# Stick-breaking attention: products widened to the full array with zero blocks, one copy moved to ScalarE, ScalarE's round reordered

**Trace summary.** How to read it: one execution, slowest core, us unless ns; L and a number is a source line. 1 busy time by engine, 2 the same in 40 slices (tenths; PEclk the granted TensorE clock), 3 DMA queues, 4 the chain that set the end, 5 groups by cost and what they waited for, 6 DMA issues and landing times. The chain is left out here.

```text
span 2820.5 us, 40435 instructions
## 1 busy us (share of the span) xinstructions
PE 2594.1 (92%) x13520; PEld 2084.8 (74%) x13521; DVE 1812.0 (64%) x2583; ACT 1489.3 (53%) x1956; POOL 322.0 (11%) x324
## 2 busy tenths in 40 slices
PE   6999899995989989679999999999999999999993
PEld 5888644434878668377978888789889888988882
DVE  3231377755330432677888887887888697788884
ACT  4111355443321432356676776776776676767774
POOL 0000023320000000211111021112111111211110
PEclk9999799986999999589999999999999999999997
DMA  4111000002520032278898898988898898889894
GB/s 157 60 45 45 1 0 1 1 1 84 185 88 32 1 107 98 65 265 280 255 296 272 294 312 255 315 291 260 275 335 255 253 310 261 247 272 340 279 334 166
DMA packets 362309, 521.31 MB, mean 185 GB/s; under 512 B 13569, under 2 KB 306433, under 8 KB 362210
## 3 DMA queue, kind: packets, MB, share of 16 engines
q1 hardware_dynamic: 351058, 481.36, 51.5%
q0 software_dynamic: 11184, 39.07, 5.8%
HBM read 483.29 MB, written 37.10 MB: 184 GB/s over the span
## 5 line engine op out<-in xcount | busy, mean ns | idle before, releaser
L1519 ACT CAST first_w_hi<-w_raw 128x2048 fp32r<-128x2048 f32 x256 | 518.7, 2049 | 51.0 <-PE ps L1920 51.0
L1882 PE MATMUL ps<-e_x_parts,first_w_hi 128*128 128x320 f32 x1824 | 475.4, 347 | 0.0
L1882 PEld LDWEIGHTS ps<-e_x_parts,first_w_hi 128*128 128x128 f32 x1824 | 343.6, 188 | 0.2
L1525 DVE TENSOR_TENSOR e_more_lo<-w_raw,first_w_hi 128x2048 fp32r<-128x2048 f32 x130 | 297.0, 2285 | 0.0
L1525 DVE TENSOR_TENSOR e_more_lo<-e_more_raw,e_more_hi 128x2048 fp32r<-128x2048 f32 x129 | 294.4, 2283 | 1.3 <-ACT e_more_hi L1519 1.3
L1525 DVE TENSOR_TENSOR first_w_lo<-w_raw,first_w_hi 128x2048 fp32r<-128x2048 f32 x128 | 292.5, 2286 | 0.0
L1880 PE MATMUL ps<-e_x_parts,first_w_lo 128*128 128x160 f32 x1216 | 290.7, 239 | 1.2 <-DVE e_x_parts L1550 1.2
L1880 PE MATMUL ps<-e_x_parts,e_more_lo 128*128 128x160 f32 x1216 | 288.1, 237 | 0.0
L1519 ACT CAST e_more_hi<-e_more_raw 128x2048 fp32r<-128x2048 f32 x130 | 255.1, 1972 | 61.4 <-PE ps L1920 53.4
L1880 PEld LDWEIGHTS ps<-e_x_parts,first_w_lo 128*128 128x128 f32 x1216 | 233.5, 192 | 1.6 <-issue 1.6
L1880 PEld LDWEIGHTS ps<-e_x_parts,e_more_lo 128*128 128x128 f32 x1216 | 232.1, 191 | 0.0
(11 more groups left out here) (335 smaller groups left out, 5724.0 us busy)
## 6 DMA issues: line engine op xcount, KB each, us to landing
w_raw<-in_w_gate_up_dram SPq DMA_DIRECT2D x196, 1024.0 KB, 5.9
e_more_raw<-in_w_gate_up_dram SPq DMA_DIRECT2D x66, 1024.0 KB, 5.3
w_raw<-in_w_down_dram SPq DMA_DIRECT2D x64, 1024.0 KB, 6.0
e_more_raw<-in_w_down_dram SPq DMA_DIRECT2D x64, 1024.0 KB, 7.2
w_raw<-in_w_in_dram SPq DMA_DIRECT2D x12, 1024.0 KB, 5.2
w_raw<-in_w_xkv_dram SPq DMA_DIRECT2D x8, 1024.0 KB, 5.5
mix_y<-in_x_dram SPq DMA_DIRECT2D x8, 512.0 KB, 4.4
w_raw<-in_w_out_dram SPq DMA_DIRECT2D x4, 1024.0 KB, 5.0
```

Source lines behind the costliest of these rows:

```text
L1519: nc.scalar.copy(dst, src).then_inc(hi_done, 1)
L1525: nc.vector.tensor_tensor(dst, src, hi.bitcast(f32), ALU.subtract).then_inc(lo_done, 1)
L1882: last = nc.tensor.matmul(bank, w_hi[s][:, tile], xp[:, kk, :], start=False, stop=(kk == KT - 1), skip_group_check=True)
```

**Timings so far.**

| quantity | value |
|---|---|
| median of 3 runs | 2815.39 us (2814.98 to 2823.26) |
| profiled execution, its own time | 2822.29 us |
| its span in the profile | 2820.5 us |
| mean granted TensorE clock | 0.943 |
| TensorE / VectorE / ScalarE / GpSimd busy | 92% / 64% / 53% / 11% |
| attention stage | about 318 to 607 us of the span |

**Task.**

```python
def stick_breaking_attention(q, k, v):          # 8 heads, 1024 tokens, head size 64
    ...
        z = jnp.einsum("bhqd,bhkd->bhqk", q[:, :, q0:q1], kb).astype(jnp.float32) * scale
        mask = s_pos < t_pos
        log_keep = jnp.where(mask, jax.nn.log_sigmoid(-z), 0.0)
        after = lax.cumsum(log_keep, axis=3, reverse=True) - log_keep
        a = jnp.where(mask, jnp.exp(jax.nn.log_sigmoid(z) + after), 0.0)
        outs.append(jnp.einsum("bhqk,bhkd->bhqd", a.astype(vb.dtype), vb))
```

**Change tried.** Every product of the stage takes all 128 rows and columns of the array: the low part of a head's queries stands in a tile whose other 64 rows are zero, and a head's values stand beside a block of zeros (stored as value, zeros, value for a pair of heads), so both heads of a pair write all 128 output rows and add up. The zeros are written once, by GpSimd and VectorE, at the start of the stage. The rounded softplus is a ScalarE copy of the full one instead of a second max on VectorE. ScalarE's round becomes exp, weights' exp, ln, copy. To make room, a few tiles outside are placed elsewhere.

```diff
@@ stage_projections
-        acc = sb("conv_acc", [P, N])
+        acc = k.k[:, 3, N:2 * N]
...
-                                nc.scalar.copy(k.v[:, th, f * 256:(f + 1) * 256], bank[:, 0:256]
+                                nc.scalar.copy(k.v[:, th, 2 * f:2 * f + 2, 0:3:2, :],
+                                               bank[:, 0:256].rearrange("p (a b c) -> p a b c", a=2, b=2)
                                                ).then_inc(ev_act, 1)
@@ stage_stick
-        def low_queries(pair):
-            return k.act_hi[:, 2 + pair % 2, :]
+        def low_queries(pair, h):
+            return (k.act_hi, k.act_lo)[h][:, 2 + pair % 2, :]
+
+        def values(pair, j, h):
+            return k.v[:, j, pair, h:h + 2, :].rearrange("p a c -> p (a c)")
@@ gpsimd
+                nc.gpsimd.memset(k.v[:, :, :, 1, :], 0.0).then_inc(blank, 1)
@@ tensor
+                            if i == 0:
+                                pe.wait_ge(low_blank, 4)
...
-                        last = nc.tensor.matmul(z(i)[:, c0:N], keys(pair, h)[own(h), ks],
-                                                low_queries(pair)[own(h), qs], start=False, stop=True)
+                        last = nc.tensor.matmul(z(i)[:, c0:N], keys(pair, h)[:, ks], low_queries(pair, h)[:, qs],
+                                                start=False, stop=True)
...
-                        nc.tensor.matmul(ps[64 * h:64 * h + 64, o_bank(n), c0:N],
-                                         k.v[:, j, (2 * pair + h) * HD:(2 * pair + h + 1) * HD],
-                                         A[:, n % NB, c0:N], start=first, stop=final,
+                        if n == 0:
+                            pe.wait_ge(blank, 1)
+                        nc.tensor.matmul(ps[:, o_bank(n), c0:N], values(pair, j, h), A[:, n % NB, c0:N],
+                                         start=first and h == 0, stop=final and h == 1,
                                          skip_group_check=True).then_inc(av_done, 1)
@@ scalar
                         if i >= NB:
-                            act.wait_ge(part_hi_done, i - NB + 1)
+                            act.wait_ge(sp_done, i - NB + 1)
                         nc.scalar.activation(E[:, i % NB, c0:N], z(i)[:, c0:N], ACT.Exp).then_inc(e_done, 1)
-                    n = i - 1
-                    if 0 <= n < NS:
-                        c0 = steps[n][4]
-                        act.wait_ge(cap_done, n + 1)
-                        nc.scalar.activation(E[:, n % NB, c0:N], E[:, n % NB, c0:N], ACT.Ln, bias=1.0
-                                             ).then_inc(l_done, 1)
                     n = i - LAG - 1
...
                         nc.scalar.activation(A[:, n % NB, c0:N], z(n)[:, c0:N], ACT.Exp).then_inc(a_done, 1)
+                    n = i - 1
+                    if 0 <= n < NS:
+                        c0 = steps[n][4]
+                        act.wait_ge(cap_done, n + 1)
+                        nc.scalar.activation(E[:, n % NB, c0:N], E[:, n % NB, c0:N], ACT.Ln, bias=1.0
+                                             ).then_inc(l_done, 1)
+                    n = i - 2
+                    if 0 <= n < NS:
+                        c0 = steps[n][4]
+                        act.wait_ge(sp_done, n + 1)
+                        if n >= NB:
+                            act.wait_ge(cum_done, n - NB + 1)
+                        nc.scalar.copy(sp_hi(n, c0), S[:, n % NB, c0:N]).then_inc(part_hi_done, 1)
@@ vector
+                for pair in range(2):
+                    for h in range(2):
+                        nc.vector.memset(low_queries(pair, h)[own(1 - h)].bitcast(f32), 0.0).then_inc(low_blank, 1)
...
-                        if n >= NB:
-                            dve.wait_ge(cum_done, n - NB + 1)
-                        nc.vector.tensor_tensor(sp_hi(n, c0), z(n)[:, c0:N], E[:, n % NB, c0:N], ALU.max
-                                                ).then_inc(part_hi_done, 1)
@@ program
-                k.v = sb(mixer, "mix_v", [P, TT, 512])
+                k.v = sb(mixer, "mix_v", [P, TT, 4, 3, HD])
```

More of the change, by code:

```diff
@@ L234, in stage_projections @@
         gain = k.y[:, 2, :]
-        scratch = (k.y[:, 3, :], k.v[:, 0:4, :].rearrange("p (a b) c -> p a (b c)", a=2))
+        spare = k.v[:, :, :, :, :].rearrange("p t a b c -> p (t a b c)")[:, 0:2 * D]
+        scratch = (k.y[:, 3, :], spare.rearrange("p (a d) -> p a d", a=2))
         def x_ready(eng, t):
@@ L351, in _ @@
                                 dve.wait_ge(ev_dve, done_at[g - 1][1])
-                            nc.vector.tensor_scalar(acc[:, :], k.y[:, f, c0:c0 + N], wc[:, 2, f:f + 1], None,
+                            nc.vector.tensor_scalar(acc, k.y[:, f, c0:c0 + N], wc[:, 2, f:f + 1], None,
                                                     ALU.mult).then_inc(conv_step, 1)
@@ L363, in _ @@
                             dve.wait_ge(mm_done, g + 1)
-                            nc.vector.tensor_tensor(k.y[:, f, c0:c0 + N], bank, acc[:, :], ALU.mult
+                            nc.vector.tensor_tensor(k.y[:, f, c0:c0 + N], bank, acc, ALU.mult
                                                     ).then_inc(ev_dve, 1)
@@ L422, in stage_stick @@
         neg_tri, neg_ones = sb("neg_tri", [P, P], f32r), sb("neg_ones", [P, P])
-        tri = sb("neg_tri_made", [P, P])
+        tri = A[:, 0, 0:P]
         mask = sb("mask_bf", [P, P], bf16)
@@ L426, in stage_stick @@
         tri_done, part_hi_done, part_lo_done = (sem("stick_" + s) for s in ("tri", "part_hi", "part_lo"))
+        blank, low_blank = sem("stick_blank"), sem("stick_low_blank")
         made, z_done, e_done, cap_done, l_done, sp_done, later_done, cum_done, a_done, av_done, o_done = (
@@ L488, in kq_lo @@
             else:
-                dst, full, hi = low_queries(pair)[own(h)], k.q, queries(pair, h)
+                dst, full, hi = low_queries(pair, h)[own(h)], k.q, queries(pair, h)
             nc.vector.tensor_tensor(dst, full[own(h), pair, :], hi[own(h)].bitcast(f32), ALU.subtract
@@ L501, in _ @@
                 pool.wait_ge(made, 2)
-                nc.gpsimd.affine_select(out=tri[:, :], in_=neg_ones[:, :], compare_op=ALU.is_ge, fill=0.0,
+                nc.gpsimd.affine_select(out=tri, in_=neg_ones[:, :], compare_op=ALU.is_ge, fill=0.0,
                                         base=0, pattern=[[-1, P]], channel_multiplier=1).then_inc(made, 1)
@@ L604, in _ @@
                 dve.wait_ge(made, 4)
-                nc.vector.tensor_copy(neg_tri[:, :], tri[:, :]).then_inc(tri_done, 1)
+                nc.vector.tensor_copy(neg_tri[:, :], tri).then_inc(tri_done, 1)
+                for pair in range(2):
+                    for h in range(2):
+                        nc.vector.memset(low_queries(pair, h)[own(1 - h)].bitcast(f32), 0.0).then_inc(low_blank, 1)
                 for m in range(4):
@@ L2034, in program @@
         k.sel = sb(ctx, "expert_of_item", [3 * NE, P], bf16)
-        k.table = sb(ctx, "item_row", [1, P * 8], i32)
         constants(nc, ctx, k)
@@ L2059, in program @@
         k.w_hi, k.w_lo = (sb(ctx, f"first_w_{s}", [P, n, UNIT], f32r) for s, n in (("hi", RAW), ("lo", SOME_LO)))
+        k.table = sb(ctx, "item_row", [1, P * 8], i32)
         k.bias = sb(ctx, "expert_bias", [3 * NE, 3 * D], bf16)
```

**Effect.** Faster: a run takes 2.4% less time than it did.

| quantity | before | after |
|---|---|---|
| median | 2817.14 us (4 runs, 2814.98 to 2823.26) | 2750.61 us (4 runs, 2749.06 to 2751.59) |
| ratio | | 0.976 (95% interval 0.9743 to 0.9777) |
| profiled execution, its own time | 2822.29 us | 2749.06 us |
| its span | 2820.5 us | 2747.2 us |
| mean granted clock | 0.943 | 0.953 |

The kernel is 66.5 us faster, 2.4%, where 16 to 18 us had been forecast. The difference is in the attention: in the profiles the last exponential of the scores comes 72.1 us earlier, and the spans differ by 73.3 us. The first comes 5.1 us later, so the 96 steps take 203.0 us instead of 280.2.

What follows compares the result with a forecast made beforehand. The prediction took the matmul stream on TensorE to bound the stick-breaking stage. Its terms summed as 2815.4 - 6 - 13 + 3 = 2799.4, so 2799 us, with 2777 to 2816 us in 8 of 10 cases.

Steps and rivals of the forecast that it cites:

- the matmul stream bounds the wide steps: Stick-breaking stage, 318 to 607 us: TensorE busy 278 of 289 us; a 512-column step is 3.38 us of matmuls end to end.
- The step that failed: Wide steps: zero blocks cost the matmul stream nothing (545 ns on 64 rows, 547 on 128), so a step keeps 3.38 us.
- VectorE's relief and ScalarE's order: Narrow steps, limited by VectorE: a 678 ns PSUM read leaves VectorE, the score bank frees earlier; 6 of 11 us idle credited.
- the clock (13 us): Stage's matmuls: about 75 of 289 us at 1.2 GHz; all at full clock would save 37 us, a third credited, 13 us.
- the full array might hold the clock: Stage's matmuls: full-array products and fewer gaps might keep TensorE's clock up, which busy time alone doesn't; within the 13 us credited.
- The loss at the start: Stage's start: four VectorE fills ahead of the first scores, 5.4 us, half hidden behind ScalarE's copies, so 3 us lost.

**Why the prediction was wrong.**

The main cause of the 66.5 us is that TensorE no longer has half-array products between full-array ones, with four changes of shape in a step: the wide step (512 query columns) went from 3.38 to 2.65 us at the same full clock. For the 48 wide steps of the 96 that is 35 us. In the kernel it was 39.2 us, between the one with only ScalarE's copy and new order (2789.85 us) and the whole change (2750.61). The rest came with VectorE's relief, ScalarE's new order and TensorE's clock, which was 0.87 on average from 318 to 607 us before; after, it was 0.68 from 318 to 342 us and 1.00 from there to the end of the steps. A product of 64 query columns on 64 rows, added to each step of the kernel after, cost 23.4 us more than the same on 128 rows. With the low part of the scores alone back on 64 rows the kernel took 21.9 us longer, with the values' product alone back on 64 columns 13.0 us. These two and the 39.2 us compare kernels timed in different series, in which the kernel before differed by up to 5 us; in the profiles the 96 steps were longer by 21.5, 13.5 and 42.5 us.

- That the matmul stream bounds the wide steps was right for the kernel before. With VectorE relieved but the products on half the array, the step kept its 3.38 us.
- The step that failed: that the zero blocks take nothing from that stream, because a product on 64 rows is recorded with 545 ns and one on 128 rows with 547. Those are durations, with modelled ends, and both products stand beside a change of shape, so both numbers can hold its price; a product with full ones on both sides (at 519.66) is recorded with 0.40 us. The distances between starts in the same trace told more: 0.24 us from one full product to the next full one (519.66 to 519.90), but 0.43 and 0.42 us before and behind the product on 64 rows. The term was set at nothing. It was 0.73 us in a wide step, and 39.2 us in the kernel, with the loss at the stage's start already paid. A wide step did not keep its 3.38 us.
- The Trainium skill, "TensorEngine Tiling (Array Packing)", section "Tiling Modes", states under its key properties that changing the tiling mode drains TensorE, and lists both 64 rows and 64 columns as modes of their own. The traces agree that the change costs time: two changes cost 0.33 us with a tiny product on 64 rows, 0.37 and 0.34 us with the large ones on 64 rows and 64 columns.
- VectorE's relief and ScalarE's order (6 us credited) and the clock (13 us) are together 19 us; with the copy on ScalarE and the new order alone, products on half the array, the kernel was 24.5 us faster, so the sum was near, but how it divides wasn't separated, and that it came near may be luck. In the profile that kernel was at the full clock from 342 to 560 us, where the kernel before was at 0.90 from 342 to 607 us, that is 53 of 265 us at 1.2 GHz and up to 26.5 us to save; the clock can be all of it. That the full array might hold the clock isn't borne out: this kernel did it with half-array products, though two of its four executions were 7 to 8 us longer at a slightly lower clock (0.951 against 0.953).
- The loss at the start, 3 us by the prediction, was 5.1. Each of VectorE's four fills took 0.91 us, and they were mostly not hidden behind ScalarE: the first scores came to wait for VectorE, whose cast of the triangle (the matrix for the sums within the block) also went from 0.23 to 1.80 us beside GpSimd's fill.
- The two parts need each other, and the prediction had no term for that. With the full array alone (33.6 us faster) TensorE waits for VectorE, and two wide steps take 6.25 us; with the relief as well each takes 2.65. So on top of the full array the relief and the new order are worth 30.1 us, 28.8 between the first and last exponential of the scores. The single parts add up to 58.1 us, not far below 66.5, but that counts twice what the clock gave back, as both kept it at 1.00 from 342 us on.

What stays open is why the low clock spells came. Before, they came with TensorE 96% busy (254.7 of 265 us); with the full array alone there were none with it 85% busy (185.2 of 218). Ahead of the spell that begins close to 360 us TensorE was busy 8.73 of 10 us; with the full array alone it was busy 7.07 of 10 us in one stretch, and the clock stayed at 1.00. The windows (stretch, length, busy us of PE, PEld, DVE, ACT, POOL, clock, DMA share, GB/s), first the kernel before, then that with the full array alone:

```profile
350.00:360.00 10.00, 8.73 (x34) 4.09 (x33) 8.11 (x15) 7.11 (x14) 4.63 (x8) 0.97 0.00 1
```

```profile
410.00:420.00 10.00, 7.07 (x32) 4.46 (x31) 9.97 (x16) 6.96 (x14) 6.55 (x8) 1.00 0.00 1
```

Busy time as the profile counts it doesn't order the two, and no run here varied the clock's cause by itself. Open too are how the relief and the new order share their part, and whether the price goes by each change of shape or by each half-array product that stands between full ones.

**What to carry to other kernels.**

Where a matmul stream is the limit, read the distances between the starts of neighbouring matmuls, at one granted clock, and compare a pair of the same shape with a pair across a change of rows or columns; equal durations prove nothing. If a small-shaped product stands alone between full ones, pad it with zeros: the low part padded to 128 rows held the stream for 0.24 us, like the products of the sums within the block beside it (0.23 and 0.24). Putting small products of one shape side by side might do as well; no run here tried it. Then look for the engine that limits the shorter stream, as both halves of such a change may be needed.

**What the runs showed of the hardware.**

A product of 64 query columns, put between full ones, held the stream for 0.03 us to the next start when it used all 128 rows, and for 0.23 us on 64 rows. The step was 2.74 us with the first and 3.07 with the second, 0.33 us longer, because neighbouring starts moved too.

Instructions of VectorE took longer beside GpSimd. In the kernel after, VectorE's cap of 512 columns took 1.51 us beside GpSimd's addition of 1.66 us. In the kernel with the full array but the engines' work as before, where one cap ran clear of the addition, it took 0.41 us. In a timeline of the kernel after:

```profile
366.62 1.66 POOL L527 TENSOR_TENSOR stick_later<-stick_later,stick_sp 128x512 f32<-128x512 f32 x1 [0.97 <-DVE stick_sp L645]
...
367.06 1.51 DVE L636 TENSOR_SCALAR stick_e<-stick_e 128x512 f32<-128x512 f32 x1
```

and in that with the full array alone, where the addition before had ended at 363.64:

```profile
364.12 0.41 DVE L629 TENSOR_SCALAR stick_e<-stick_e 128x512 f32<-128x512 f32 x1
```

The slow cap ends at 368.57, after the addition's recorded end at 368.28. The Trainium skill, "SBUF — State Buffer", section "Terms", calls the port pair that the two engines share an exclusive lock, held for a whole instruction; the overlap here fits that, though no run took GpSimd's addition away. In the wide steps of the kernel after VectorE's own round, drawn out by this, takes 2.63 us (two caps start at 364.43 and 367.06), so it has next to no room left beside the matmul stream's 2.65.
